# Expert weights of a hybrid decoder block: twenty slots of 8 KB in place of ten of 16 KB

### What does this kernel compute?

```
hgu = xb @ w_gate_up[e] + b_gate_up[e]
gate, up = jnp.split(hgu, 2, axis=-1)
gate = jnp.minimum(gate, SWIGLU_LIMIT); up = jnp.clip(up, -SWIGLU_LIMIT, SWIGLU_LIMIT)
act = gate * jax.nn.sigmoid(SWIGLU_ALPHA * gate)
return ((up + 1.0) * act) @ w_down[e] + b_down[e]
```

### What was edited?

Each chunk of 2 MB is cut into two pieces of 1 MB, so that an expert has 12 pieces (HALVES) and the ring 20 slots of 8 KB a partition. The two slots of a former slot lie side by side, so the memory is the same. A gate/up piece is one k step: of the 16 KB that a partition had in a chunk it takes the first or the second 8 KB. A down piece is two j steps. Each piece is a DMA of its own with its own `landed` semaphore. PE raises `used` after each piece (ten times an expert; piece 7 raises `gu_t` and piece 11 `yd_t`), and SP waits per piece. For k = 6 and 7 both pieces are waited for ahead of the first matmul. The order of the matmuls is the same.

```diff
 CHUNKS = 6
-NSLOT = 10
+HALVES = 2 * CHUNKS
+NSLOT = 20
+HALF = 2048
...
-        def chunk_source(e, i):
-
-            if i < 4:
-                return w_gu[0, bass.ds(e, 1), i * 256:(i + 1) * 256, :].rearrange("o (p k) n -> p (o k n)", p=P)
-            return w_dn[0, bass.ds(e, 1), (i - 4) * 512:(i - 3) * 512, :].rearrange("o (p k) n -> p (o k n)", p=P)
+        slots = [buffer[:, i, HALF * h:HALF * (h + 1)] for buffer, order in (
+            (early, range(4)), (ring, [(MIX_FILLS + i) % MRING for i in range(MRING)]), (last_slots, range(2)))
+            for i in order for h in range(2)]
+
+        def piece_source(e, i):
+
+            half = i % 2
+            if i < 8:
+                rows = w_gu[0, bass.ds(e, 1), i // 2 * 256:(i // 2 + 1) * 256, :].rearrange("o (p k) n -> p (o k) n", p=P)
+                return rows[:, half:half + 1, :]
+            rows = w_dn[0, bass.ds(e, 1), (i // 2 - 4) * 512:(i // 2 - 3) * 512, :].rearrange("o (p k) n -> p (o k) n", p=P)
+            return rows[:, 2 * half:2 * half + 2, :]
+
+        def slot_view(slot, i):
+
+            return slots[slot].rearrange("p (k n) -> p k n", k=1 if i < 8 else 2)
...
             def first_fill(c):
 
-                sp.dma_start(slots[c], chunk_source(c // CHUNKS, c % CHUNKS)).then_inc(landed[c], 16)
+                for q in (2 * c, 2 * c + 1):
+                    sp.dma_start(slot_view(q, q % HALVES), piece_source(q // HALVES, q % HALVES)).then_inc(landed[q], 16)
...
-            def chunk_used(e, i):
-
-                if i in (3, 5):
-                    sp.wait_ge((gu_t, yd_t)[i // 5], e + 1)
+            def piece_used(e, i):
+
+                if i in (7, 11):
+                    sp.wait_ge((gu_t, yd_t)[i // 11], e + 1)
                 else:
-                    sp.wait_ge(used, e * 4 + (min(i, 3) + 1))
+                    sp.wait_ge(used, e * 10 + (i + 1 if i < 7 else i))
...
-            def gate_up_chunk(chunk, i):
-
-                w = chunk.rearrange("p (k n) -> p k n", k=2)
-                for k in (2 * i, 2 * i + 1):
+            def gate_up_pieces(piece, ks, next_expert=0):
+
+                for k in ks:
+                    w = piece(k + next_expert)
                     for up in range(2):
                         last = gate_up(k, w, up)
-                last.then_inc(used, 1)
+                    last.then_inc(used, 1)
...
-                gate_up_chunk(chunk(2), 2)
-                w = chunk(3).rearrange("p (k n) -> p k n", k=2)
+                gate_up_pieces(piece, (4, 5))
+                last_two = [piece(6), piece(7)]
                 for k in (6, 7):
-                    last = gate_up(k, w, 0)
+                    last = gate_up(k, last_two[k - 6], 0)
                 last.then_inc(gate_t, 1)
                 for k in (6, 7):
-                    last = gate_up(k, w, 1)
-                last.then_inc(gu_t, 1)
+                    gate_up(k, last_two[k - 6], 1).then_inc((used, gu_t)[k - 6], 1)
...
-                for i in range(4, 6):
-                    w = chunk(i).rearrange("p (k n) -> p k n", k=4)
-                    for j in range(4):
-                        if i == 4 and j % 2 == 0:
-                            pe.wait_ge(at_v, e * 2 + (p * NE * 2 + j // 2 + 1))
+                for i in range(8, 12):
+                    w = piece(i)
+                    if i < 10:
+                        pe.wait_ge(at_v, e * 2 + (p * NE * 2 + i - 7))
+                    for j in (i % 2 * 2, i % 2 * 2 + 1):
...
-                    last.then_inc(used if i == 4 else yd_t, 1)
+                    last.then_inc(used if i < 11 else yd_t, 1)
```

More of the change, by code:

```diff
@@ L431, in first_sweep_fills @@
         def first_sweep_fills(slot):
-            return len([c for c in range(CHUNKS * NE) if c % NSLOT == slot])
+            return len([c for c in range(HALVES * NE) if c % NSLOT == slot])
         def key_tiles(j):
@@ L517, in _ @@
             first_fill(9)
-            def chunk_used(e, i):
-                if i in (3, 5):
-                    sp.wait_ge((gu_t, yd_t)[i // 5], e + 1)
+            def piece_used(e, i):
+                if i in (7, 11):
+                    sp.wait_ge((gu_t, yd_t)[i // 11], e + 1)
                 else:
-                    sp.wait_ge(used, e * 4 + (min(i, 3) + 1))
+                    sp.wait_ge(used, e * 10 + (i + 1 if i < 7 else i))
             def next_fill(r, q):
-                e, i = (NSLOT + q) // CHUNKS, (NSLOT + q) % CHUNKS
-                chunk_used(r * TURN + q // CHUNKS, q % CHUNKS)
+                e, i = (NSLOT + q) // HALVES, (NSLOT + q) % HALVES
+                piece_used(r * TURN + q // HALVES, q % HALVES)
                 slot = q % NSLOT
-                sp.dma_start(slots[slot], chunk_source(r * TURN + e, i)).then_inc(landed[slot], 16)
+                sp.dma_start(slot_view(slot, i), piece_source(r * TURN + e, i)).then_inc(landed[slot], 16)
             with sp.Fori(0, TURNS) as r:
-                for q in range(CHUNKS * TURN):
+                for q in range(HALVES * TURN):
                     next_fill(r, q)
-            for q in range(CHUNKS * NE - NSLOT - CHUNKS * TURN * TURNS):
+            for q in range(HALVES * NE - NSLOT - HALVES * TURN * TURNS):
                 next_fill(TURNS, q)
@@ L541, in sweep @@
                     sp.wait_ge(done_t, p)
-                    for i in range(CHUNKS):
-                        chunk_used(e + (p * NE - 1), i)
-                        sp.dma_start(slots[i], chunk_source(e, i)).then_inc(landed[i], 16)
+                    for i in range(HALVES):
+                        piece_used(e + (p * NE - 1), i)
+                        sp.dma_start(slot_view(i, i), piece_source(e, i)).then_inc(landed[i], 16)
             more_sweeps(sp, most_chosen(sp), sweep)
@@ L1002, in one_expert @@
                 down_bias()
[L1003 to L1007 removed]
+                for i in range(8, 12):
[3 more added lines that the diff above has]
+                    for j in (i % 2 * 2, i % 2 * 2 + 1):
                         for half in range(2):
[L1009 to L1012 removed]
+                            last = mm(bk[2][half * SLOTS:(half + 1) * SLOTS, :], actT[:, j, i // 2 - 4, :],
+                                      w[:, j % 2, half * 512:(half + 1) * 512],
+                                      start=False, stop=(i == 11 and j == 3), skip_group_check=True)
+                    last.then_inc(used if i < 11 else yd_t, 1)
                 if not final:
@@ L1016, in one_expert, with first_experts @@
                     pe.wait_ge(xg_a, e + (p * NE + 2))
-                    gate_up_chunk(chunk(CHUNKS), 0)
-            def first_experts(p, chunk):
+                    gate_up_pieces(piece, (0, 1), HALVES)
+            def first_experts(p, piece):
                 pe.wait_ge(late_in, 4 * 16)
@@ L1033, in first_experts @@
                 pe.wait_ge(xg_a, p * NE + 1)
-                gate_up_chunk(chunk, 0)
+                gate_up_pieces(piece, (0, 1))
                 first_gather(range(4, KC)).then_inc(gath_t, 1)
```

30 lines of the change are left out of this document (14 added, 16 removed).

### What did one profiled run look like?

How to read it: one execution, slowest core, us unless ns; L and a number is a source line. 1 busy time by engine, 2 the same in 40 slices (tenths; PEclk the granted TensorE clock), 3 DMA queues, 4 the chain that set the end, 5 groups by cost and what they waited for, 6 DMA issues and landing times.

```text
span 1198.9 us, 17797 instructions
## 1 busy us (share of the span) xinstructions
PE 1134.8 (95%) x7222; PEld 537.8 (45%) x7222; DVE 357.5 (30%) x852; ACT 232.9 (19%) x477; POOL 100.9 (8%) x102
## 2 busy tenths in 40 slices
PE   5989989999999999999999999999999999999996
PEld 5879868785333333333333333333333333333332
DVE  5887775854211111111111121111111111111112
ACT  4565445653000000000000000000000000000002
POOL 3233222660000000000000000000000000000000
PEclk9989999999999999999999999999999999999998
DMA  8334425868999999999999999999999999999994
GB/s 290 107 139 142 140 106 227 330 221 338 425 427 429 427 429 429 428 428 429 429 429 429 429 429 429 429 429 429 428 429 429 429 429 429 429 429 428 429 427 207
DMA packets 46200, 439.65 MB, mean 367 GB/s; under 512 B 7042, under 2 KB 7124, under 8 KB 21588
## 3 DMA queue, kind: packets, MB, share of 16 engines
q1 hardware_dynamic: 45728, 438.18, 87.9%
q0 software_dynamic: 304, 0.92, 0.2%
q10 hardware_dynamic: 132, 0.04, 0.0%
HBM read 438.08 MB, written 1.05 MB: 366 GB/s over the span
## 4 chain that ended last, share of the span: by engine, by line
PE 65%; DMA 19%; DVE 10%; ACT 4%; issue 2%; POOL 0%; ACTq 0%; SPq 0%; DVEq 0%; POOLq 0%
PE bank L931 23%; PE bank L1009 16%; DMA ring<-in_w_gate_up_dram 7%; DMA early<-in_w_gate_up_dram 7%; PE bank L647 4%; DMA last_slots<-in_w_gate_up_dram 4%; PE bank L649 4%; PE bank L648 4%; PE bank L923 4%; PE bank L947 2%; PE bank L940 2%; DVE u_tmp L1761 2%; PE bank L999 2%; PE bank L914 2%; ACT u_tmp L1277 1%
## 5 line engine op out<-in xcount | busy, mean ns | idle before, releaser
L1761 DVE TENSOR_SCALAR u_tmp<-bank 128x512 f32<-128x512 f32 x32 | 22.1, 692 | 656.8 <-PE bank L931 656.8
L931 PE MATMUL bank<-early,reg_s 128*64 128x512 f32 x832 | 186.0, 596 | 4.5 <-DMA early<-in_w_gate_up_dram 3.9
L931 PE MATMUL bank<-ring,reg_s 128*64 128x512 f32 x800 | 178.7, 596 | 3.8 <-DMA ring<-in_w_gate_up_dram 3.8
L1070 ACT ACTIVATE reg_s<-bank 128x128 f32<-128x128 f32 (+8 forms) x144 | 57.4, 421 | 353.3 <-PE bank L1009 247.6
L1277 ACT ACTIVATE u_tmp<-u_tmp 128x512 f32<-128x512 f32 x32 | 20.2, 630 | 497.4 <-DVE u_tmp L1761 497.4
L931 PEld LDWEIGHTS bank<-early,reg_s 128*64 128x64 f32 x832 | 57.1, 137 | 129.4 <-issue 117.5
L647 PE MATMUL bank<-uh,wh 128*128 128x272 f32 (+1 forms) x352 | 106.1, 301 | 8.0 <-DVE wl L1384 8.0
L931 PEld LDWEIGHTS bank<-ring,reg_s 128*64 128x64 f32 x800 | 55.4, 137 | 124.7 <-issue 117.6
L648 PE MATMUL bank<-ul,wh 128*128 128x272 f32 (+1 forms) x352 | 101.9, 289 | 0.0
L649 PE MATMUL bank<-uh,wl 128*128 128x272 f32 (+1 forms) x352 | 101.8, 289 | 0.0
L931 PE MATMUL bank<-last_slots,reg_s 128*64 128x512 f32 x416 | 93.0, 596 | 1.9 <-DMA last_slots<-in_w_gate_up_dram 1.9
(11 more groups left out here) (278 smaller groups left out, 1215.7 us busy)
## 6 DMA issues: line engine op xcount, KB each, us to landing
early<-in_w_gate_up_dram SPq DMA_DIRECT2D x52, 2048.0 KB, 29.9
ring<-in_w_gate_up_dram SPq DMA_DIRECT2D x50, 2048.0 KB, 31.4
ring<-in_w_down_dram SPq DMA_DIRECT2D x26, 2048.0 KB, 31.1
last_slots<-in_w_gate_up_dram SPq DMA_DIRECT2D x26, 2048.0 KB, 30.9
early<-in_w_down_dram SPq DMA_DIRECT2D x26, 2048.0 KB, 32.6
last_slots<-in_w_down_dram SPq DMA_DIRECT2D x12, 2048.0 KB, 33.4
ring<-in_w_in_dram SPq DMA_DIRECT2D x11, 2048.0 KB, 8.0
ring<-in_w_out_dram SPq DMA_DIRECT2D x4, 2048.0 KB, 8.3
```

Of the source, the lines that this page charges most:

```text
L931: last = mm(bk[up][half * SLOTS:(half + 1) * SLOTS, :], xg[:, k, :], w[:, k % 2, up * D + half * 512:up * D + (half + 1) * 512], start=Fal ...
L1070: return a.activation(out, in_, ACT.Copy)
L1761: v.tensor_scalar(by_hidden_tile(gateS), hidden_rows(bk[0][:, :]), LIMIT, None, ALU.min).then_inc(clip_v, 1)
```

### How long did it take before?

| what | value |
|---|---|
| median of three executions | 1200.17 us |
| the profiled execution | 1200.84 us |
| its span (first to last instruction) | 1198.9 us |
| PE busy | 1134.8 us, 95% |
| DVE, ACT, POOL busy | 30%, 19%, 8% |
| DMA queue q1 (SP's transfers) | 438.18 MB, 87.9% of the 16 engines' span |
| mean granted clock of TensorE | 0.992 |

### What was predicted before the run?

The prediction took the stream of weights to bound the kernel: from the profiled 1200.84 us, +9.9 for smaller packets, -1.9 for earlier release, less 0.67 for that execution's excess over the median, gave 1208.2 us, range 1199.2 to 1214.4.

### What happened to the run time?

The kernel now needs 1.1% more time.

Four executions of the changed kernel have a median of 1214.64 us (1214.18 to 1214.86), four of the kernel before 1199.96 (1198.08 to 1201.76). The ratio is 1.0111 with a 95% interval of 1.0095 to 1.0127, that is 11 to 15 us slower. The profiled execution took 1214.86 us, its span is 1213.1, 14.2 more than before.

The account below looks back on a forecast made before the run.

Follow-up runs that it names:

- one_dma_8k: The kernel before, still one DMA and one release per 2 MB chunk, but with rows dealt so that packets are 8 KB; 1214.65 us, ratio 1.012.
- packets_4k: The kernel before with ten slots and chunk-wise waits, but two DMAs a chunk and 4 KB packets for the experts' weights; 1242.82 us, ratio 1.035.

### What carries over to other kernels?

Where a stream of transfers sets the end and its queue is never empty, the size of the contiguous run that one packet moves is worth more than finer releases: here eight more packets an engine and chunk, about 9 ns each, cost 13.6 us, and the release bought at most 1.0 us. To price such an edit, take the longest stretch of back-to-back packets in the trace, even of a more distant size, rather than a short one of the right size. And subtract what executions of one kernel differ by ahead of the stage, by measuring from mark to mark inside the stage.

### What was not expected of the hardware?

**An issue can block.** Two rows of the timeline of SP's queue in the changed kernel, from 560 to 640, four issues each:

```profile
588.21 8.46 SPq L542 DMA_DIRECT2D ring<-in_w_gate_up_dram  x4
...
596.95 10.89 SPq L542 DMA_DIRECT2D ring<-in_w_down_dram  x4
```

These are 2.1 to 2.7 us an issue, and a single one in the chain above is 1.93, against 0.33 for one at 307.45 in the earlier trace rows. They are not waits for PE; all that SP waited for PE from 560 to 700 is this (us in total, times, longest):

```profile
SPq L542 <- PE bank L1019: 1.1, 1, 1.1
```

The page's row on issues and landings of the changed kernel, against the earlier trace rows, and the same rows of one_dma_8k and of packets_4k:

```profile
early<-in_w_gate_up_dram SPq DMA_DIRECT2D x104, 1024.0 KB, 26.2
```

```profile
early<-in_w_gate_up_dram SPq DMA_DIRECT2D x52, 2048.0 KB, 32.1
```

```profile
early<-in_w_gate_up_dram SPq DMA_DIRECT2D x104, 1024.0 KB, 17.8
```

A landing comes 26.2 us behind its issue, which at 2.486 us a piece is some 10.5 pieces under way, though 20 slots are there. By the same working one_dma_8k has 6.5 DMAs of 2 MB under way and packets_4k 6.9 of 1 MB. In packets for one engine, completions included, these are estimates of 95, 110 and 118, closer together than the DMAs or the bytes. That the queue takes no more than about so many at a time is what these rows suggest; no run changed the number alone. With one_dma_8k, which has 8 KB packets too, an issue takes longer still. The timeline of its queue:

```profile
1009.34 10.86 SPq L535 DMA_DIRECT2D early<-in_w_down_dram  x2
...
1020.46 9.07 SPq L535 DMA_DIRECT2D early<-in_w_gate_up_dram  x2
```

That is 4.5 to 5.4 us for each 2 MB. Such blocked issues are why SP fills a third of the chain of the changed kernel. They cost nothing there, as the queue behind them is at 1.01 all the time; on an engine with other work to do they might, which no run here tried.

**Half-clock stretches come and go.** The windows of the last expert's first down matmuls, before, and of a stretch of the mixer in the changed kernel; the last but two column is the granted clock:

```profile
1179.90:1183.30 3.40, 3.40 (x10) 0.96 (x10) 0.00 (x0) 0.00 (x0) 0.00 (x0) 0.50 0.33 135
```

```profile
174.70:178.10 3.40, 3.40 (x19) 3.40 (x18) 1.52 (x7) 1.63 (x3) 0.84 (x1) 0.50 1.02 412
```

In each, PE runs 3.4 us at 0.50, 1.2 of 2.4 GHz, with PE busy throughout. The first is the 1.7 us by which 8.74 differs from 7.04, and the kernel before, run again, does not have it. PE had stood idle for 1.09 us shortly ahead of it, but for 1.08 us at the same place of the changed kernel too, where the clock stayed up. The second costs at most half its length, 1.7 us of the 2.8 by which the changed kernel's stream began later; the windows of the kernel before have that stage at 1.00:

```profile
172.00:178.00 6.00, 5.84 (x53) 5.25 (x46) 2.53 (x9) 3.44 (x8) 1.29 (x1) 1.00 1.00 401
```

So has the changed kernel run again (1.00 in 172 to 178). It has a slow place elsewhere, behind its last landing, where 16 instructions take 5.35 us for 3.65 (PE's timeline):

```profile
1184.86 5.35 PE L942 MATMUL bank<-last_slots,reg_s 128*64 128x512 f32 x16 [2.14 <-DMA last_slots<-in_w_gate_up_dram]
```

A difference of this size between two single profiles is no evidence about an edit.

**DMAs over half of the partitions** ran at 222 to 394 GB/s from slice 8 on, in one execution of 1586.3 us and three of 1987 to 2090; why the rate climbs along the run was not found.
